# Third expert's up weights asked for right behind the output stage, spreading products of the last two experts behind the first expert's products

## The chip, the cores and the metric

The kernel runs on one core of a Trainium2 chip. A core has five engines with programs of their own: TensorE (PE, matrix products; PEld is its weight load), VectorE (DVE), ScalarE (ACT), GpSimd (POOL) and SyncE (SP). They meet only at semaphores. Sixteen DMA engines carry the transfers that SP, ACT and POOL ask for, each on its own queue: q1 is SP's, q10 ACT's, q0 POOL's. The metric is the device time of one execution in microseconds (us).

## The reference

One step of a decoder layer for 512 prompt tokens and 64 sample tokens, 576 rows of 1024 numbers:

```python
h = x + merged @ w_out                      # after three gated branches
h = h + hier_moe(rmsnorm(h, norm2_g), ...)  # what this case is about
y = rmsnorm(h, final_g)

def hier_moe(x, ...):                       # 4 groups of 8 experts, 512 hidden columns
    group  = argmax(softmax(x @ rg_w + rg_b))
    w_exp  = normalised top 2 of softmax(x @ re_w[group] + re_b[group])
    for each of the 32 experts:
        hidden = silu(x @ e_wg) * (x @ e_wu)
        out   += (hidden * weight of this expert for this token) @ e_wd
```

Each expert has a gate, an up and a down matrix of 2 MiB each in float32, 201 MB for all 32.

## The kernel before

The branches and the output product come first, with float32 products built from a high and a low part. In the last part, the mixture of experts, each token is sent to its two experts alone: every expert has a list of up to 64 tokens.

**Routing.** When the last output product is added to `h`, PE turns the rows and makes the logits (L691, L698), with the router's weights `wr` and biases `rb`, which SP had loaded long before. DVE turns logits into expert numbers, places in the lists (`il`, step "lists", L1003) and, for the last two experts, a spreading matrix `wcol` (step "weights", L1029). ACT meanwhile scales the rows (L888) and stores them to HBM as `normed_tokens` in five transfers on its own queue (L891), which count the semaphore `x2_stored` up to 80.

**Gathers.** POOL waits for `x2_stored` at 80 and then for "lists". It fetches the tokens of expert 0 by an indirect DMA (L1117, `gather(0)`), writes zeros to the output rows of the last two experts by two more (L1122, semaphore `cleared`), waits until both have landed, and only then gathers for experts 1 and 2. Later gathers follow PE's use of the two buffers `xg`.

**Experts on PE.** The order is written out by hand in `moe_pe`: `turn_in(0)` transposes the gathered rows (L803); then for each expert e come `gate_up(e)` (32 products of gate and up, L670 and L671; steps ("gh", e) after the first half and ("gu", e) after the second), `turn_in(e + 1)`, `down(e - 1)` (L677) and `turn_h(e)` (L832). DVE copies the turned tokens out of PSUM (`xs`, L1034) and multiplies the hidden halves (`h2`, L1052). ACT computes the Silu (L905). Between the routing steps PE runs `idle_products` (L665), which write a bank that nobody reads.

**Spreading products.** The last two experts' outputs aren't scattered through HBM but spread to token rows by PE at the end. Their matrix `wsel` is made early: 20 small products per expert (L796, 40 matmul instructions) from `wcol` into banks 6, 4 and 5, and three copies by ACT (L898, L899). Before, this stands ahead of `turn_in(0)`, with eight idle products behind it. `down(0)`, which writes bank 4, waits for the copies.

**Weights.** SP's program `moe_sp` loads matrix n of expert e (0 gate, 1 up, 2 down) in two halves of 1 MiB with `load(e, n)` (L619) into nine slots in turn, three experts' worth. The slots lie over tensors of earlier stages. `load(2, 1)` goes to slot 7, which covers the bytes of `wr` and `rb`, so it waits for the step "lg", at which both have been read, and for `x2_stored` (L630, L631). `load(2, 2)` goes to slot 8, over the routing's small tiles; it waits for "weights" and for the gathers of experts 0 and 1 (L633 to L635). From expert 3 on a load waits for the products that free its slot:

```python
            load(2, 2)
            for e in range(3, EX + 1):
                if e < EX:
                    for f in range(2):
                        pe_m.wait(sp, ("gu" if f else "gh", e - 3))
                        load(e, 0, (f,))
                        load(e, 1, (f,))
```

SP issues in program order, so nothing of expert 3 is asked for before `load(2, 2)`.

Of the kernel before, what the change touches and what calls it, by code (L numbers as in the profile page):

```python
# [24 lines left out]
ACT = mybir.ActivationFunctionType  # L25
AX = mybir.AxisListType
F32 = mybir.dt.float32
# [5 lines left out]
KD = D // 128  # L33
SEQ = 512
DB, DS = 8, 8
NS = DB * DS
NT = SEQ + NS
W = 512
NB = W // 128
TILES = [(128 * t, 128) for t in range(SEQ // 128)] + [(SEQ, NS)]  # L40
# [9 lines left out]
NG, NE = 4, 8  # L50
EX = NG * NE
# [106 lines left out]
def build(nc, x_prompt, x_sample, state_rwkv_S, state_rwkv_shift, cache_mem_k, cache_mem_v, mem_prompt,  # L158
# [6 lines left out]
    with ctx:  # L165
# [9 lines left out]
        def sb(name, shape, dtype=F32, at=None):  # L175
            n = 4
            for s in shape[1:]:
                n *= s
            return nc.alloc_sbuf_tensor_at(name, shape, dtype, offset=place(n) if at is None else at)
# [5 lines left out]
        psum = [banks8[:, b, :] for b in range(8)]  # L185
# [18 lines left out]
        ident = sb("ident", [128, 128])  # L204
# [3 lines left out]
        late_at = cursor[0]  # L208
# [16 lines left out]
        wh_at, spare_at = place(24576), place(24576)  # L225
# [114 lines left out]
        slots = [sb(f"slot{n}", [128, 4096], F32, at) for n, at in enumerate(slot_at)]  # L340

        x2 = sb("x2", [128, 5, D], F32, z3 + 36864)
        wr = sb("wr", [128, KD, NG + EX], F32, spare_at + 22528)
        rb = sb("rb", [128, NG + EX], F32, spare_at + 23680)
        hT = sb("hT", [128, 2, 4, 128], F32, z + 18432)
        sqj = sb("sqj", [128, 512], F32, z + 23040)
        iota_i = sb("iota_i", [128, CAP], I32, z + 25344)
# [47 lines left out]
        wsel = sb("wsel", [128, 2, NT], F32, late_at)  # L395
# [12 lines left out]
        lg = route_tile("lg", [128, 5, NG + EX])  # L408
# [205 lines left out]
        def moe_sp(sp):  # L614

            def load(e, n, halves=(0, 1)):
                slot = (3 * e + n) % NSLOT
                for f in halves:
                    sp.dma_start(slots[slot][:, 2048 * f:2048 * f + 2048], (wgu[n] if n < 2 else wdn)[e][:, f, :]).then_inc(eslot_loaded[slot][f], 16)  # L619

            for n in range(3):
                load(0, n)
            sp.dma_start(fgb[:, :], final_g.rearrange("(a d) -> a d", a=1).to_broadcast([128, D])).then_inc(fg_loaded, 16)
            sp.wait_ge(unit_used, len(units) - 1)
            for n in range(2):
                load(1, n)
            sp.wait_ge(unit_used, len(units))
            load(1, 2)
            load(2, 0)
            dve_t.wait(sp, "lg")  # L630
            sp.wait_ge(x2_stored, 80)  # L631
            load(2, 1)
            dve_t.wait(sp, "weights")  # L633
            for n in range(2):
                sp.wait_ge(gathered[n], 16)  # L635
# [7 lines that stand above are left out]
                if e > 3:  # L643
                    pe_m.wait(sp, ("d", e - 4))
                    load(e - 1, 2)
            pe_m.wait(sp, ("d", EX - 3))
            for n in range(2):
                sp.wait_ge(scattered[n], 16 * (EX // 2 - 1))
            sp.wait_ge(cleared, 32)
            general_sp(sp)  # L650

            for t, (t0, tn) in enumerate(TILES):
                for k in range(2):
                    sp.dma_start(yb[t][0:tn, D * k:D * k + D], y_d.rearrange("(n k) d -> n k d", k=2)[t0:t0 + tn, k, :])\
                        .then_inc(yb_loaded[t][k], 16)
            for t in range(4):
                dve_f.wait(sp, ("y", t))
                sp.dma_start(y_prompt[0, 128 * t:128 * t + 128, :], h[:, t, :]).then_inc(stored, 16)
            dve_f.wait(sp, ("y", 4))
            sp.dma_start(y_sample.rearrange("b t d -> (b t) d"), h[0:NS, 4, :]).then_inc(stored, 16)  # L660
            sp.wait_ge(stored, 16 * (6 + NB + 5))

        def idle_products(pe, bank, n):
            for _ in range(n):
                pe.matmul(psum[bank][:, 0:128], ones[:, :], before[:, :], start=True, stop=True)  # L665
# [104 lines left out]
        def moe_pe(pe):  # L770
# [17 lines left out]
                    mm = pe.matmul(psum[6][p:p + 64, 0:2 * EX], place1[0:tn, n, :], row1[0:tn, n, :, :], start=(n == 0), stop=(n == 9))  # L788
            pe_t.done(mm, "lists")
            idle_products(pe, 7, 16)  # L790
            dve_t.wait(pe, "weights")
            for i in range(2):
                for t, (_, tn) in enumerate(TILES):
                    to = psum[6 - 2 * i][:, 128 * t:128 * t + tn] if t < 4 else psum[5][:, 64 * i:64 * i + 64]
                    for p in (0, 64):
                        mm = pe.matmul(to[p:p + 64, :], wcol[0:tn, 5 * i + t, :], ident[0:tn, 0:tn], start=True, stop=True)  # L796
            pe_t.done(mm, "weights")
            idle_products(pe, 7, 8)

            def turn_in(e):  # L800
                pe.wait_ge(gathered[e % 2], 16 * (e // 2 + 1))
# [4 lines left out]
            def gate_up(e):  # L806
                dve_e.wait(pe, ("xs", e))
                if e >= 2:
                    dve_e.wait(pe, ("h", e - 2))
                for f in range(2):  # L810
                    for n in range(2):
                        pe.wait_ge(eslot_loaded[(3 * e + n) % NSLOT][f], 16 * ((3 * e + n) // NSLOT + 1))
                    mm = expert_in(pe, psum[e % 2], xs[e % 2], slots[3 * e % NSLOT], slots[(3 * e + 1) % NSLOT], range(4 * f, 4 * f + 4))
                    pe_m.done(mm, ("gu" if f else "gh", e))
# [35 lines left out]
            for e in range(EX + 1):  # L850
                if e == EX - 1:
                    dve_e.wait(pe, ("xs", e))
                    mix_h(0)
                    mix_h(1)
                if e < EX:
                    gate_up(e)
                if e + 1 < EX:
                    dve_e.wait(pe, ("xs", e))
                    turn_in(e + 1)
                if e:  # L860
                    down(e - 1)
                if e < EX:
                    turn_h(e)
# [18 lines left out]
        def moe_act(act, seq):  # L882
            dve_t.wait(act, "ms")
            act_t.done(act.activation(rstd[:, 0:5], ssq[:, 0:5], ACT.Sqrt), "root")
            dve_t.wait(act, "rstd")
            dve_o.wait(act, ("h", OUTS - 1, 4))
            for t, (t0, tn) in enumerate(TILES):
                act_t.done(act.activation(x2[0:tn, t, :], h[0:tn, t, :], ACT.Identity, scale=rstd[0:tn, t:t + 1]), ("x2", t))  # L888
            for t, (t0, tn) in enumerate(TILES):
                act_t.wait(act, ("x2", t))  # L890
                act.dma_start(xn2_d[t0:t0 + tn, :], x2[0:tn, t, :]).then_inc(x2_stored, 16)  # L891
            dve_t.wait(act, "dg")
            act_t.done(act.activation(pex[:, :, :], pex[:, :, :], ACT.Exp), "exp_g")
            dve_t.wait(act, "de")
            act_t.done(act.activation(pg[:, 3, :], pg[:, 3, :], ACT.Exp), "exp_e")
            pe_t.wait(act, "weights")
            for i in range(2):
                act.activation(wsel[:, i, 0:SEQ], psum[6 - 2 * i][:, :], ACT.Copy)  # L898
            act_t.done(act.activation(wsel[:, :, SEQ:NT], psum[5][:, 0:2 * NS].rearrange("p (i n) -> p i n", i=2), ACT.Copy), "weights")  # L899

            for e in range(EX):
                pe_m.wait(act, ("gu", e))
                if e >= 1:
                    dve_e.wait(act, ("h", e - 1))
                act_e.done(act.activation(sg[:, :], psum[e % 2][64:128, :], ACT.Silu), ("silu", e))  # L905
            general_act(act)

            act.activation(rstd[:, 5:6], ones[:, 0:1], ACT.Sqrt)

            def scaled(t):  # L910
                tn = TILES[t][1]
                act.wait_ge(yb_loaded[t][0], 16)
                act_f.done(act.activation(yb[t][0:tn, 0:D], yb[t][0:tn, 0:D], ACT.Identity, scale=c12[0:tn, 0, t:t + 1]), ("scaled", t))

            scaled(0)
            scaled(1)
            for t, (_, tn) in enumerate(TILES):
                if t < 3:
                    scaled(t + 2)
                dve_f.wait(act, ("sum", t))  # L920
                if t >= 1:
                    act_f.wait(act, ("sq", t - 1))
                act_f.done(act.activation(sqx[0:tn, :], h[0:tn, t, :], ACT.Square, accum_out=ssq[0:tn, t:t + 1]), ("sq", t))
                act_f.wait(act, ("sq", t))
                act_f.done(act.activation(rstd[0:tn, t:t + 1], ssq[0:tn, t:t + 1], ACT.Sqrt, bias=rstd[0:tn, 6:7], scale=1.0 / D),
                           ("root", t))
# [2216 lines left out]
```

## Time and profile before

| what | value |
|---|---|
| median of 3 runs | 1274.1 us (1273.21 to 1274.55) |
| profiled execution, its own time | 1273.13 us |
| its span in the trace | 1271.0 us |
| PE busy (share of the span) | 1176.8 us (93%) |
| DVE, ACT, POOL busy | 452.2, 322.7, 93.1 us |
| chain that ended last, by engine | PE 66%, DMA 19%, DVE 6%, SP's queue 6% |
| bytes moved by DMA | 283.18 MB, 223 GB/s over the span |

The busy times are means over stages with different limits. The change lies between 741 us, where the output product ends, and about 800 us, where the experts run in a steady rhythm, so the stretches there have to be read by themselves. All times below are microseconds from the start of the span.

### The profile page before, as it was taken

To read this page: it belongs to the slowest core of one execution; us is meant where nothing else is said; L and a number is where in the kernel's file an instruction comes from. 1 tells how busy PE (TensorE), PEld (TensorE's weight loads), DVE (VectorE), ACT (ScalarE), POOL (GpSimd) and SP (SyncE) were. 2 spreads that over 40 slices of the span, in tenths; PEclk is the share of its full clock that TensorE was granted. 3 is DMA by queue.
4 is the path that set the end of the run, shared out by engine and by line. 5 is a ranking of instruction groups with operands and counts; after the bars stand their busy time and mean duration, and the time that the engine had idled before them with its cause. 6 is when DMAs were issued, how large, how long until landed. Compare 5 with 4: busy or idle time off the path is not lost.

```text
span 1271.0 us, 22247 instructions
## 1 busy us (share of the span) xinstructions
PE 1176.8 (93%) x9742; PEld 851.4 (67%) x9742; DVE 452.2 (36%) x814; ACT 322.7 (25%) x568; POOL 93.1 (7%) x132
## 2 busy tenths in 40 slices
PE   8999899999999999999999998999888887888885
PEld 7889789898898789999998884333333332333331
DVE  5347856553464453333334142121111111111116
ACT  5454333444315452322323231000000000000004
POOL 2100000001000100000000002111111111111100
PEclk9999999999999999999999999999999999999998
DMA  8210103202324822232236488999999999999995
GB/s 244 68 34 2 35 14 82 82 2 72 133 67 127 248 84 76 82 93 75 77 115 223 163 314 318 419 419 417 419 419 420 419 420 419 420 419 419 420 419 215
DMA packets 113419, 283.18 MB, mean 223 GB/s; under 512 B 23779, under 2 KB 71093, under 8 KB 88746
## 3 DMA queue, kind: packets, MB, share of 16 engines
q1 hardware_dynamic: 107546, 269.93, 56.0%
q0 software_dynamic: 5120, 9.46, 2.0%
q10 hardware_dynamic: 656, 2.36, 0.5%
q8 instruction: 78, 1.28, 0.4%
q14 instruction: 19, 0.16, 0.0%
HBM read 273.44 MB, written 15.60 MB: 227 GB/s over the span
## 4 chain that ended last, share of the span: by engine, by line
PE 66%; DMA 19%; DVE 6%; SPq 6%; issue 1%; ACT 1%; DVEq 0%; ACTq 0%
DMA slot<-in_e_wu_dram 18%; PE bank L1465 7%; PE bank L670 7%; PE bank L1398 6%; PE bank L1400 6%; PE bank L1399 6%; SPq L619 6%; PE bank L677 4%; PE bank L1525 2%; PE bank L1526 2%; PE bank L1527 2%; PE bank L1684 1%; PE bank L1638 1%; PE bank L1695 1%; PE bank L1577 1%
## 5 line engine op out<-in xcount | busy, mean ns | idle before, releaser
L670 PE MATMUL bank<-slot,xs 128*64 128x512 f32 x512 | 248.3, 634 | 60.8 <-DMA slot<-in_e_wu_dram 59.9
L671 PE MATMUL bank<-slot,xs 128*64 128x512 f32 x512 | 249.4, 637 | 0.0
L670 PEld LDWEIGHTS bank<-slot,xs 128*64 128x64 f32 x512 | 69.8, 145 | 204.5 <-issue 201.4
L1034 DVE TENSOR_TENSOR xs<-bank,g2x 128x512 f32<-128x512 f32 x32 | 22.1, 691 | 315.6 <-PE bank L803 315.6
L1398 PE MATMUL bank<-xnh,wh 128*128 128x256 f32 (+1 forms) x448 | 133.1, 297 | 0.6 <-DVE mt L3029 0.6
L1400 PE MATMUL bank<-xnh,low 128*128 128x256 f32 (+1 forms) x448 | 132.6, 296 | 0.0
L1399 PE MATMUL bank<-xnl,wh 128*128 128x256 f32 (+1 forms) x448 | 132.6, 296 | 0.0
L905 ACT ACTIVATE sg<-bank 64x512 f32<-64x512 f32 x32 | 19.0, 593 | 444.2 <-PE bank L671 444.2
L2581 DVE TENSOR_TENSOR low<-ring,wh 128x1536 fp32r<-128x1536 f32 (+1 forms) x45 | 89.9, 2005 | 78.2 <-ACT wh L2220 71.1
L677 PE MATMUL bank<-slot,ht 128*64 128x512 f32 x512 | 116.9, 598 | 0.5 <-DVE ht L1062 0.5
L1398 PEld LDWEIGHTS bank<-xnh,wh 128*128 128x128 f32 x448 | 85.0, 190 | 1.3 <-issue 1.2
L1399 PEld LDWEIGHTS bank<-xnl,wh 128*128 128x128 f32 x448 | 85.0, 190 | 0.0
L1400 PEld LDWEIGHTS bank<-xnh,low 128*128 128x128 f32 x448 | 85.0, 190 | 0.0
L2220 ACT ACTIVATE wh<-ring 128x1536 fp32r<-128x1536 f32 (+1 forms) x45 | 75.4, 1682 | 34.7 <-PE bank L1460 25.1
L677 PEld LDWEIGHTS bank<-slot,ht 128*64 128x64 f32 x512 | 34.0, 136 | 59.7 <-issue 53.0
L1525 PE MATMUL bank<-xnh,wh 128*128 128x256 f32 (+1 forms) x224 | 68.7, 307 | 1.3 <-DVE low L2581 0.7
L671 PEld LDWEIGHTS bank<-slot,xs 128*64 128x64 f32 x512 | 69.8, 145 | 0.0
L1526 PE MATMUL bank<-xnl,wh 128*128 128x256 f32 (+1 forms) x224 | 66.9, 299 | 0.0
L1527 PE MATMUL bank<-xnh,low 128*128 128x256 f32 (+1 forms) x224 | 66.9, 299 | 0.0
L1131 POOL DMA_INDIRECT expert_outputs<-yo,il x30 | 30.5, 1018 | 375.9 <-DVE ht L1062 375.9
L1398 PE MATMUL bank<-oh,wh 128*128 128x256 f32 (+1 forms) x192 | 56.9, 296 | 0.0
L1399 PE MATMUL bank<-ol,wh 128*128 128x256 f32 (+1 forms) x192 | 56.8, 296 | 0.0
(529 smaller groups left out, 2096.5 us busy)
## 6 DMA issues: line engine op xcount, KB each, us to landing
slot<-in_e_wg_dram SPq DMA_DIRECT2D x64, 1024.0 KB, 27.7
slot<-in_e_wu_dram SPq DMA_DIRECT2D x64, 1024.0 KB, 27.8
slot<-in_e_wd_dram SPq DMA_DIRECT2D x64, 1024.0 KB, 28.2
ring<-in_w_in_dram SPq DMA_DIRECT2D x13, 1024.0 KB, 5.4
ring<-in_w_in_dram SPq DMA_DIRECT2D x24, 512.0 KB, 4.3
ring<-in_w_branch_dram SPq DMA_DIRECT2D x24, 256.0 KB, 4.8
kvs<-in_cache_mem_k_dram SPq DMA_DIRECT2D x8, 512.0 KB, 5.7
kvs<-in_cache_mem_v_dram SPq DMA_DIRECT2D x8, 512.0 KB, 5.9
```

The costliest lines, as they stand in the source:

```text
L619: sp.dma_start(slots[slot][:, 2048 * f:2048 * f + 2048], (wgu[n] if n < 2 else wdn)[e][:, f, :]).then_inc(eslot_loaded[slot][f], 16)
L670: pe.matmul(out[64:128, :], tok, wg[:, FF * k:FF * k + FF], start=(k == 0), stop=(k == KD - 1))
L671: mm = pe.matmul(out[0:64, :], tok, wu[:, FF * k:FF * k + FF], start=(k == 0), stop=(k == KD - 1))
L677: mm = pe.matmul(out[64 * c:64 * c + 64, :], hidden[:, f, :], wd[:, D * f + 512 * c:D * f + 512 * c + 512], start=(f == 0), stop=(f == 3))
L1398: pe.matmul(part, w_h, xh_(k, cols), start=(k == 0), stop=False)
L1399: pe.matmul(part, w_h, xl_(k, cols), start=False, stop=False)
L1400: mm = pe.matmul(part, w_l, xh_(k, cols), start=False, stop=(k == nk - 1))
L1465: mm = pe.matmul(bank[0:tn, :], x_, w_, start=a, stop=z_)
L1525: pe.matmul(part, whi[:, w_], xnh[:, k, cols], start=(k == 0), stop=False)
L1526: pe.matmul(part, whi[:, w_], xnl[:, k, cols], start=False, stop=False)
L1527: mm = pe.matmul(part, wlo[:, w_], xnh[:, k, cols], start=False, stop=(k == KD - 1))
L2581: dve.tensor_tensor(unit_low(u), unit_raw(u), unit_high(u).bitcast(F32), ALU.subtract)\
```

## The change

Four edits, which belong together:

- `wr` and `rb` move from the end of the spare region to `late_at`, over constants of earlier stages. Slot 7 no longer covers them.
- SP no longer waits for "lg" and `x2_stored` ahead of `load(2, 1)`; the two halves are issued right behind `load(2, 0)`. The waits ahead of `load(2, 2)` stay.
- The 40 spreading products become the function `late_weights`, called behind `gate_up(0)` and ahead of `turn_in(1)`. The eight idle products behind them are dropped.
- ACT's wait and its three copies to `wsel` move behind the Silu of expert 0.

```diff
-        wr = sb("wr", [128, KD, NG + EX], F32, spare_at + 22528)
-        rb = sb("rb", [128, NG + EX], F32, spare_at + 23680)
+        wr = sb("wr", [128, KD, NG + EX], F32, late_at)
+        rb = sb("rb", [128, NG + EX], F32, late_at + 1152)
...
             load(2, 0)
-            dve_t.wait(sp, "lg")
-            sp.wait_ge(x2_stored, 80)
             load(2, 1)
             dve_t.wait(sp, "weights")
...
             idle_products(pe, 7, 16)
-            dve_t.wait(pe, "weights")
-            for i in range(2):
...
-            pe_t.done(mm, "weights")
-            idle_products(pe, 7, 8)
+            def late_weights():
+                dve_t.wait(pe, "weights")
+                for i in range(2):
...
+                pe_t.done(mm, "weights")
...
                 if e < EX:
                     gate_up(e)
+                if e == 0:
+                    late_weights()
                 if e + 1 < EX:
...
-            pe_t.wait(act, "weights")
-            for i in range(2):
-                act.activation(wsel[:, i, 0:SEQ], psum[6 - 2 * i][:, :], ACT.Copy)
...
                 act_e.done(act.activation(sg[:, :], psum[e % 2][64:128, :], ACT.Silu), ("silu", e))
+                if e == 0:
+                    pe_t.wait(act, "weights")
+                    for i in range(2):
+                        act.activation(wsel[:, i, 0:SEQ], psum[6 - 2 * i][:, :], ACT.Copy)
...
```

## Rows read from the trace of the kernel before

**Rows 1.** Busy time by stretch: PE, PEld, DVE, ACT, POOL, then PEclk, DMA share, GB/s.

```profile
800.00:820.00 20.00, 20.00 (x97) 7.30 (x93) 3.76 (x7) 1.19 (x2) 2.04 (x2) 1.00 1.02 419
...
1200.00:1220.00 20.00, 16.61 (x78) 6.49 (x76) 2.31 (x4) 1.01 (x2) 1.02 (x1) 1.00 1.01 419
```

**Rows 2.** The chain that ended last, in order of time: start, us, what.

```profile
1187.73 28.02 DMA slot<-in_e_wu_dram
...
1215.89 0.61 PE bank L670
```

**Rows 3.** Timeline of SP's queue, 742 to 776 us: start, us, line, operation.

```profile
742.53 1.13 SPq L619 DMA_DIRECT2D slot<-in_e_wg_dram  x2
761.28 0.80 SPq L619 DMA_DIRECT2D slot<-in_e_wu_dram  x2
774.80 0.80 SPq L619 DMA_DIRECT2D slot<-in_e_wd_dram  x2
```

**Rows 4.** What SP's queue waited for, 730 to 780 us: total, times, longest.

```profile
SPq L631 <- DMA normed_tokens<-x: 17.6, 1, 17.6
SPq L635 <- DMA xg<-normed_tokens,il: 12.6, 1, 12.6
```

**Rows 5.** Busy time by stretch of 2 us, columns as in rows 1.

```profile
760.00:762.00 2.00, 1.56 (x39) 1.30 (x38) 0.62 (x3) 0.00 (x0) 0.00 (x0) 1.00 0.03 12
...
770.00:772.00 2.00, 2.00 (x19) 2.00 (x20) 0.00 (x0) 1.98 (x4) 0.55 (x1) 1.00 0.01 2
```

**Rows 6.** DMA queues from 742 to 761 us: packets, MB, share of 16 engines.

```profile
q1 hardware_dynamic: 576, 4.19, 58.4%
q10 hardware_dynamic: 656, 2.36, 30.4%
```

**Rows 7.** DMA queues from 752 to 754 us.

```profile
q1 hardware_dynamic: 67, 0.52, 67.3%
q10 hardware_dynamic: 68, 0.28, 33.8%
```

**Rows 8.** Timeline of DVE, 762 to 768 us.

```profile
762.70 0.28 DVE L1003 SCALAR_TENSOR_TENSOR il<-bank,half_row,empty 128x64 int32<-128x64 f32 x1
```

**Rows 9.** Timeline of POOL, 763 to 773 us, with the idle time before.

```profile
763.96 1.25 POOL L1117 DMA_INDIRECT xg<-normed_tokens,il  x1 [18.76 <-DVE pg L1008]
...
766.84 1.26 POOL L1122 DMA_INDIRECT expert_outputs<-xg,il  x1 [0.31 <-issue]
771.45 1.05 POOL L1117 DMA_INDIRECT xg<-normed_tokens,il  x1 [3.35 <-DMA expert_outputs<-xg,il]
```

**Rows 10.** The two zero writes of L1122: time from issue to landing.

```profile
DMA to landing us min/median/max: 3.8/3.9/3.9
```

**Rows 11.** DMA issues from 771 to 772.6 us: count, us to landing.

```profile
xg<-normed_tokens,il POOLq DMA_INDIRECT x1, 3.3
```

**Rows 12.** Timeline of PE, 762 to 772 us.

```profile
762.25 3.84 PE L665 MATMUL bank<-before,ones 128*128 128x128 f32 x32
767.29 2.64 PE L796 MATMUL bank<-ident,wcol 128*64 128x128 f32 x40 [1.20 <-DVE wcol L1029]
...
771.75 0.64 PE L803 MATMUL bank<-ident,xg 128*128 128x128 f32 x4
```

**Rows 13.** Timeline of ACT, 769 to 773 us.

```profile
769.98 1.09 ACT L898 ACTIVATE wsel<-bank 128x512 f32<-128x512 f32 x2 [6.22 <-PE bank L796]
...
771.26 1.28 ACT L905 ACT_TABLE_LOAD   x1
```

**Rows 14.** The chain in order of time, first and second expert's products.

```profile
773.83 0.42 PE bank L670
...
784.06 0.85 PE bank L670
```

**Rows 15.** Busy time by stretch of 1 us, columns as in rows 1.

```profile
781.00:782.00 1.00, 0.00 (x0) 0.00 (x0) 1.00 (x2) 0.00 (x0) 0.28 (x1) 1.00 1.01 426
...
784.00:785.00 1.00, 1.00 (x6) 0.32 (x4) 0.00 (x0) 0.00 (x0) 0.00 (x0) 0.50 0.97 410
```

More of the change, by code:

```diff
@@ L790, in moe_pe @@
             idle_products(pe, 7, 16)
-            dve_t.wait(pe, "weights")
-            for i in range(2):
[L793 to L796, printed above, removed]
-            pe_t.done(mm, "weights")
-            idle_products(pe, 7, 8)
+            def late_weights():
+                dve_t.wait(pe, "weights")
+                for i in range(2):
+                    for t, (_, tn) in enumerate(TILES):
+                        to = psum[6 - 2 * i][:, 128 * t:128 * t + tn] if t < 4 else psum[5][:, 64 * i:64 * i + 64]
+                        for p in (0, 64):
+                            mm = pe.matmul(to[p:p + 64, :], wcol[0:tn, 5 * i + t, :], ident[0:tn, 0:tn], start=True, stop=True)
+                pe_t.done(mm, "weights")
             def turn_in(e):
@@ L895, in moe_act @@
             act_t.done(act.activation(pg[:, 3, :], pg[:, 3, :], ACT.Exp), "exp_e")
-            pe_t.wait(act, "weights")
-            for i in range(2):
-                act.activation(wsel[:, i, 0:SEQ], psum[6 - 2 * i][:, :], ACT.Copy)
-            act_t.done(act.activation(wsel[:, :, SEQ:NT], psum[5][:, 0:2 * NS].rearrange("p (i n) -> p i n", i=2), ACT.Copy), "weights")
             for e in range(EX):
@@ L905, in moe_act @@
                 act_e.done(act.activation(sg[:, :], psum[e % 2][64:128, :], ACT.Silu), ("silu", e))
+                if e == 0:
+                    pe_t.wait(act, "weights")
+                    for i in range(2):
+                        act.activation(wsel[:, i, 0:SEQ], psum[6 - 2 * i][:, :], ACT.Copy)
+                    act_t.done(act.activation(wsel[:, :, SEQ:NT], psum[5][:, 0:2 * NS].rearrange("p (i n) -> p i n", i=2), ACT.Copy), "weights")
             general_act(act)
```

## Prediction

> **What bounds the kernel now.** I read the busy times by stretch first. In the expert part the DMA share stays at 1.01 or 1.02 and the rate near 419 GB/s in all 23 stretches of 20 us from 780 to 1240 us, of which the rows show the second and the last but one [rows 1]. PE is full at 800 us and has gaps at 1200 us: it eats the lead of weights loaded ahead of it, and from then on works at the weights' pace. The chain in order of time says the same: a half of an up matrix, in flight for 28.02 us, lands at 1215.75, and the product that needs it starts at 1215.89 [rows 2]. What follows is a fixed tail. So the end is set by the time from which the weights' queue is never empty again, plus the bytes behind that time at 419 GB/s. A microsecond of PE, DVE or ACT counts only if it moves that time.
>
> Which time is it? SP's timeline shows the weights asked for at 742.53 (gate, expert 2), 761.28 (up, expert 2), 774.80 (down, expert 2) [rows 3], and those of expert 3 come behind in program order. The stretches of 2 us around them show a DMA share of 0.03 at 760 and 0.01 at 770 [rows 5]: both times the queue had run dry. Only with the issue at 774.80 does it stay full. SP's waits tell what held each: the store of the normed tokens until 761.28 (17.6 us), and a gather until 774.80 (12.6 us) [rows 4]. The second is `gathered[1]`: expert 1's gather starts at 771.45 [rows 9] and takes 3.3 us to land [rows 11], which gives 774.75.
>
> Whatever is loaded before 774.80 is thus long landed by then, in both kernels. **Asking for the up weights at 743.7 (742.53 + 1.13) in place of 761.28 is worth nothing by itself: the bytes leave one idle stretch and open a longer one behind it. The change is worth what it does to the landing of expert 1's gather.**
>
> **The change, part by part.**
>
> *The up weights, 17.6 us earlier.* They are two halves of 1 MiB, 2.10 MB, and at 419 GB/s take 5.0 us. In their new place they are asked for by 744.5, behind the 4.19 MB of weights and ahead of the five stores of normed tokens, 2.36 MB on ACT's queue, that the trace has from 742 to 761 [rows 6]. Those two kept the 16 engines for 58.4% and 30.4% of these 19 us, 16.9 us in all, and at 760 to 762 nothing is left [rows 5]. So it is one stretch of work without holes, and 5.0 us more of it ends 5.0 us later, whoever comes last. The stores come last: while both queues have work, the weights get 67.3% of the engines' time and the stores 33.8%, 0.52 MB against 0.28 [rows 7]. At that ratio the weights added finish ahead of the stores. `x2_stored` therefore goes from 761.3 to 766.3. Bounds: 0, if the stores kept their pace, and 5.5.
>
> The Trainium skill, "DMA: Bandwidth & Descriptors", section "Queues, rings and completion order", says that each DMA engine goes round-robin between the queues for which it has work, a whole packet at a time. It speaks against this change, as a store does not pass loads on another queue but shares the engines with them. The trace agrees that they share, though at 2 to 1 in time. What equal turns would give is the first rival.
>
> *The gathers.* POOL waits for `x2_stored` and for "lists". Before, "lists" is the later one: the instruction ends at 762.98 [rows 8], and `gather(0)` starts at 763.96, 0.98 later [rows 9]. So there is a cover of 1.7 us (761.3 to 762.98), and 5.0 us of delay goes 3.3 us past it. `gather(0)` starts near 767.2. Behind it on POOL queue the two zero writes, the second 2.88 us after (766.84 - 763.96), then the wait for their landing, then expert 1's gather. The zero writes took 3.8 and 3.9 us to land [rows 10], beside the last of the up weights. With those gone from that stretch I expect something between this and the 3.3 us that a gather takes on idle engines [rows 11], at most 1.0 us less. Expert 1's gather then starts 2.3 to 3.3 us later than 771.45, lands as much later, and moves the issue at 774.80 as much. The middle with a small gain is 2.6.
>
> *The spreading products.* Taken from in front of `turn_in(0)`: 2.64 us of products [rows 12] and eight idle products behind them. Neither is ahead of the loads in SP's program, so this is worth nothing at 774.80. It lets `turn_in(0)`, at 771.75 before, start when `gather(0)` lands, at 767.2 + 3.3 = 770.5. In the new place the 2.64 us stand between ("gu", 0) and `turn_in(1)`, and everything of PE behind them comes about 2.6 us later. The work that hides this is the lead of weights: behind the issue near 777.4 stand 2.1 MB of expert 2 and, as ("gh", 0) and ("gu", 0) come, 4.2 MB of expert 3, 15.0 us of transfers, to about 793.5. The next loads are asked for at ("gh", 1), and need a microsecond to start. Cover gone, each microsecond of ("gh", 1) past 792.5 counts in full.
>
> *PE's clock.* With the products and the idle products gone, PE rests from 766.1 (762.25 + 3.84 [rows 12]) to 770.5. The trace shows what a rest can do: after PE had stood still at 781 to 782, the granted clock at 784 is 0.50, the 1.2 GHz level of 2.4 [rows 15], and a pair of products takes 0.85 us in place of 0.42 [rows 14]. Here four such pairs would cost 1.7 us, all sixteen of an expert 6.9. I take 1.7. Now the second pair starts 2.1 us after the turn (771.75 [rows 12] to 773.83 [rows 14]) and 15 pairs end at 780.1; then it is 770.5 + 2.1 + 15 x 0.42 + 1.7 = 780.6. From there to the second pair of expert 1 it is now 4.0 us (784.06 [rows 14]); with the 2.64 us of late products and seven more pairs (2.9 us at full speed, 6.0 at half) ("gh", 1) comes at 790.1 to 793.2, where the queue needs it by 792.5. The cover holds, with little over.
>
> *ACT.* The copies to `wsel`, two at 1.09 us together and a small one [rows 13], follow expert 0's Silu. `down(0)`, behind all of `gate_up(1)`, waits for them, some 7 us later. If a table had to be loaded around them, it is 1.28 us each way [rows 13], and still hidden. Nothing. *Addresses of `wr` and `rb`*, and SP's two waits: no instruction more or less that takes time.
>
> **Sum.** Delay of the stores 5.0, less POOL's cover 1.7, less 0.7 for faster zero writes: +2.6 us at 774.80, passed on one to one to 1215.75 and the end. The profiled execution's own time, 1273.13 (span 1271.0 and 2.1 around it), becomes 1275.7. The median of the runs shown lies 1.0 above it, so 1274.1 becomes 1276.7, that is 0.2% more. A measurement of this kernel can tell from no change about 0.2%, 2.55 us: the forecast sits on the edge.
>
> **Rivals.**
>
> *The stores keep their pace.* If each queue got half the engines' time while both have work, the stores, at most 2.36 MB from 752 on [rows 6, 7], would at 0.21 MB per us be through by 763.2, about when "lists" is there. POOL would start as now, the zero writes would be free of the up weights, and expert 1's gather would come up to 1.0 us earlier: 1273.1, and no more, since "lists" holds it. For it: a store's packet is half a weight's, which may be an accident of the stretch. Against it: 67 to 34 [rows 7]. It decides if `x2_stored` comes by 763.
>
> *Nothing happens.* With a sharing in between, the delay of the stores is about the 1.7 us that POOL has to spare, and the issue at 774.80 stays: 1274.1.
>
> *PE starves the queue.* If the rest brings the lower clock for the whole of the first expert, 6.9 us in place of 1.7, then ("gu", 0) comes at 785.8, and the same steps behind it bring ("gh", 1) at 795.3 to 798.4. The queue would stand dry for 3 to 6 us beside the 2.6: 1280 to 1283. It decides from ("gh", 1) later than 792.5. For it: the margin is 2 us and less, and the rest, 4.4 us, is longer than the one that made the clock fall at 784. Against it: at 784 to 787 only four pairs are slow.
>
> **How the numbers follow.** The delayed chain: 0.58, with 1275.5 to 1278 as its own range (2.3 to 3.3, with half a microsecond of spread between runs and up to 1 us less if the stores lose less). Stores keep their pace: 0.15. Nothing: 0.10. Starved: 0.11. Something that I don't see and that gains: 0.06. The likeliest gives 1276.7. The range takes in the first three cases and the start of the fourth: 1273.0 to 1280.0. The first case falls half and half on both sides of 0.2%: slower 0.29 + 0.11 = 0.40; within 0.2%: 0.29 + 0.15 + 0.10 = 0.54; faster 0.06.
>
> **What would show it.** SP issues expert 2's up weights near 743.7 with no wait. POOL's first gather starts near 767.2 with a wait that ends with the stores; at 764 the first rival holds. The down weights of expert 2 are asked for near 777.4, and from 766 to 778 the engines carry little but gathers. From there to 1240 the rate is 419 GB/s in every stretch; a stretch near 793 with less is starvation. `turn_in(0)` starts near 770.5, L796 stands behind L671. The prediction is wrong if the end doesn't move with the issue of expert 2's down weights, or if something else than expert 1's gather releases that.

## The result and the profile after

The changed kernel takes 1276.67 us, the median of 20 runs, and the kernel before, run beside it, 1273.91 (20 runs). The ratio is 1.0024 with a 95% interval of 1.0014 to 1.0033: 0.14 to 0.33% slower, with the middle at 3.1 us. In the second comparison (run e10 below) the ratio is 1.0021 (1.0011 to 1.0031).

The profiled execution took 1274.45 us, with a span of 1272.3. That is the fastest of the 20 runs, 1.3 us above the profiled execution of before, so this one trace shows less than the median. What it does not show comes up in e2 and e10.

SP's queue, from its timeline (it answers to [rows 3]):

```profile
743.61 1.12 SPq L619 DMA_DIRECT2D slot<-in_e_wu_dram  x2
776.39 0.81 SPq L619 DMA_DIRECT2D slot<-in_e_wd_dram  x2
```

and what it waited for [rows 4]:

```profile
SPq L633 <- DMA xg<-normed_tokens,il: 31.6, 1, 31.6
```

The up weights leave 17.7 us earlier, with no wait, and the down weights behind them leave 1.6 us later. The wait for the gather, 12.6 us before, is now 31.6: the time won at the one load is waited out at the next.

The timeline of POOL [rows 9] shows where the 1.6 us come from:

```profile
766.67 1.25 POOL L1117 DMA_INDIRECT xg<-normed_tokens,il  x1 [21.52 <-DVE wcol L1029]
...
769.56 0.99 POOL L1122 DMA_INDIRECT expert_outputs<-xg,il  x1 [0.31 <-issue]
773.05 1.04 POOL L1117 DMA_INDIRECT xg<-normed_tokens,il  x1 [2.50 <-DMA expert_outputs<-xg,il]
```

The first gather starts 2.7 us later, and the gather of expert 1 1.6 us later. The releaser named on the first line, a DVE instruction of step "weights", is a guess by nearness in time, as POOL's program doesn't wait for it. "lists", which POOL does wait for, ended at 762.35, and what else it waits for are the stores (e3 below shows both at once). From 756 to 758 us the queues still share the engines as in [rows 7]:

```profile
q1 hardware_dynamic: 72, 0.58, 68.6%
q10 hardware_dynamic: 67, 0.27, 33.3%
```

In the kernel before, the stores by then had them almost to themselves:

```profile
q10 hardware_dynamic: 230, 0.82, 100.2%
q1 hardware_dynamic: 4, 0.02, 2.0%
```

The zero writes found the engines empty, and landed faster [rows 10]:

```profile
DMA to landing us min/median/max: 2.4/2.5/2.7
```

PE [rows 12] rests for 4.57 us until the first gather has landed:

```profile
761.62 3.84 PE L663 MATMUL bank<-before,ones 128*128 128x128 f32 x32
770.03 0.81 PE L801 MATMUL bank<-ident,xg 128*128 128x128 f32 x4 [4.57 <-DMA xg<-normed_tokens,il]
771.62 1.12 PE L668 MATMUL bank<-slot,xs 128*64 128x512 f32 x1 [0.79 <-DVE xs L1034]
...
777.54 0.59 PE L668 MATMUL bank<-slot,xs 128*64 128x512 f32 x1
```

and the stretches show the price of the rest in the third column from the right, the granted clock, and the rate of the transfers in the last (columns as in [rows 1]):

```profile
766.00:768.00 2.00, 0.00 (x0) 0.00 (x0) 0.61 (x1) 0.00 (x0) 1.25 (x1) 1.00 0.00 0
...
774.00:776.00 2.00, 2.00 (x8) 0.53 (x6) 0.00 (x0) 0.00 (x0) 1.10 (x2) 0.50 0.25 76
776.00:778.00 2.00, 2.00 (x10) 0.59 (x8) 0.00 (x0) 0.00 (x0) 0.00 (x0) 0.65 0.61 146
778.00:780.00 2.00, 2.00 (x12) 0.67 (x10) 0.00 (x0) 0.00 (x0) 0.00 (x0) 1.00 0.90 365
...
792.00:794.00 2.00, 2.00 (x12) 0.62 (x7) 0.00 (x0) 0.21 (x1) 0.00 (x0) 1.00 1.00 389
```

The first expert's products run at 1.2 GHz until about 777. The transfer queue is empty around 766, where the early up weights have left nothing, and has only gathers and the two zero writes until 776. From 780 on it is full, and nearly so at 792 too (389 GB/s), where a starved queue would have shown. The chain in order of time has the delay at its end [rows 2]:

```profile
776.16 0.85 PE bank L668
777.01 0.69 PE bank L668
777.70 0.43 PE bank L668
...
781.57 2.42 PE bank L795 x40
...
1189.08 27.98 DMA slot<-in_e_wu_dram
1217.19 0.61 PE bank L668
```

The half of an up matrix that landed at 1215.75 now lands at 1217.06, 1.3 us later, and the span is 1.3 us longer. The first part of this chain runs over PE's products and not over SP's down weights. It can't tell which of the two sets the end, because a load that stands in the queue is booked in it as in flight (27.98 us for 1.05 MB, which at 419 GB/s take 2.5). e1 can.

**A measure that holds between executions.** The first 740 us are the same work in every kernel here, yet the issue of expert 1's down weights, which ends them, lies between 741.1 and 745.0 us in the profiles. So spans are compared behind that issue below ("behind"): before 1271.0 - 741.69 = 529.3 us, changed 1272.3 - 741.63 = 530.7. "Down" is the issue of expert 2's down weights, behind the same point: 33.1 before, 34.8 changed.

### The profile page after: what moved, and what is told of

Its sections match the earlier page's. It is cut to its first block, busy times and chain, and to the rows that moved or that the text cites. A ratio compares the mean times of both kernels' runs of the same rounds, so it can differ in the third digit from the quotient of the medians.

```text
span 1272.3 us, 22214 instructions
## 1 busy us (share of the span) xinstructions
PE 1177.4 (93%) x9726; PEld 851.7 (67%) x9726; DVE 452.0 (36%) x814; ACT 323.0 (25%) x568; POOL 93.5 (7%) x132
## 4 chain that ended last, share of the span: by engine, by line
PE 67%; DMA 19%; DVE 6%; SPq 5%; ACT 1%; issue 1%; DVEq 0%; ACTq 0%
DMA slot<-in_e_wu_dram 18%; PE bank L668 7%; PE bank L1465 7%; PE bank L1398 6%; PE bank L1400 6%; PE bank L1399 6%; SPq L619 5%; PE bank L675 4%; PE bank L1525 2%; PE bank L1526 2%; PE bank L1527 2%; PE bank L1684 1%; PE bank L1638 1%; PE bank L801 1%; PE bank L1695 1%
```

## The experiments

Each was timed beside the kernel before: e1 to e4 together on one chip, e5 to e8 on a second and e9 and e10 on a third. Each has one profile.

| run | ratio (95%) | behind, us | down, us |
|---|---|---|---|
| before | 1 | 529.3 | 33.1 |
| the change | 1.0024 (1.0014 to 1.0033) | 530.7 | 34.8 |
| e1, early up weights alone | 1.0011 (1.0000 to 1.0022) | 531.8 | 35.6 |
| e2, spreading products alone | 1.0012 (0.9998 to 1.0025) | 530.4 | 32.9 |
| e3, the change, one half early | 1.0006 (0.9992 to 1.0020) | 530.5 | 33.1 |
| e4, the change, zero writes last | 1.0022 (1.0008 to 1.0035) | 532.1 | 30.7 |
| e5, the change, PE kept busy | 1.0020 (1.0009 to 1.0031) | 531.5 | 35.3 |
| e6, e2 with PE kept busy | 1.0005 (0.9997 to 1.0014) | 529.6 | 32.7 |
| e7, before, zero writes last | 0.9982 (0.9969 to 0.9996) | 527.3 | 29.5 |
| e8, e7 with PE filled | 0.9982 (0.9970 to 0.9993) | 526.1 | 28.8 |
| e9, e8 with early up weights | 0.9985 (0.9977 to 0.9994) | 526.8 | 29.9 |
| e10, the change again | 1.0021 (1.0011 to 1.0031) | 531.4 | 35.0 |

**e1: the early up weights alone.** On the kernel before:

```diff
-        wr = sb("wr", [128, KD, NG + EX], F32, spare_at + 22528)
+        wr = sb("wr", [128, KD, NG + EX], F32, late_at)
...
-            dve_t.wait(sp, "lg")
-            sp.wait_ge(x2_stored, 80)
             load(2, 1)
```

> Only the early up weights and the moved router weights; the spreading products stay in front of the first expert. Theory (the stores of the normed tokens come 4 to 5 us later and take the gathers with them): expert 2's down weights asked for at 776 to 777 in place of 774.8, POOL's first gather at 766.5 to 767, time +1.3 to +2.8 us, as the whole change. Rival (PE rests cold behind the moved spreading products and starves the weights' queue): this run has no such rest, so no change against before, within 0.5 us.

The ratio's middle is 1.4 us. In the profile the gather and the down weights come later, though PE's products stand in the order in which they stood and the clock stays up behind 770. (`wr` and `rb` move too. They do in e2 as well, where the down weights come as before, so the move by itself delays nothing there.) POOL's first gather, from its timeline:

```profile
768.28 1.25 POOL L1115 DMA_INDIRECT xg<-normed_tokens,il  x1 [22.38 <-DVE wcol L1027]
```

and SP's down weights, from SP's:

```profile
777.99 0.80 SPq L619 DMA_DIRECT2D slot<-in_e_wd_dram  x2
...
786.82 0.33 SPq L619 DMA_DIRECT2D slot<-in_e_wg_dram  x1
```

The last line is the load that the first half of expert 1's products releases. Before, it was:

```profile
788.32 0.33 SPq L619 DMA_DIRECT2D slot<-in_e_wg_dram  x1
```

Behind the issue at 742.39 the gather starts 25.9 us later, where before it was 22.3 (763.96 - 741.69), and the down weights are asked for 2.5 us later than before. The stretch behind is 2.5 us longer: one to one. PE can't be what made it so, as its products here are ahead: the load that they release is asked for 44.4 us behind the issue, where before it was 46.6. The rival said no change, and the profile speaks against it; the ratio alone, whose interval begins at 1.0000, doesn't rule it out.

**e2: the spreading products alone.** The change, with the up weights held for the stores:

```diff
             load(2, 0)
+            sp.wait_ge(x2_stored, 80)
             load(2, 1)
```

> Only the spreading products moved behind the first expert; the up weights wait for the stores as before. Theory: down weights of expert 2 asked for at 774.8, time within 0.5 us of before, although the first expert's products run at the lower clock. Rival (starved queue): +1.3 to +2.8 us, with a stretch near 791 us below 400 GB/s.

Here the rival has its place. The down weights are asked for as before (32.9), and still the stretch behind is 1.1 us longer in the profile. The ratio has its middle at 1.5 us, which its interval does not quite tell from nothing. The stretches, and SP's load that the first half of expert 1's products releases, show why:

```profile
790.00:792.00 2.00, 2.00 (x10) 0.62 (x8) 0.00 (x0) 0.00 (x0) 0.00 (x0) 0.88 1.00 399
792.00:794.00 2.00, 2.00 (x12) 0.67 (x10) 0.00 (x0) 0.00 (x0) 0.00 (x0) 1.00 0.72 168
794.00:796.00 2.00, 2.00 (x12) 0.62 (x9) 0.00 (x0) 0.17 (x1) 0.00 (x0) 1.00 0.85 356
```

```profile
792.40 0.33 SPq L619 DMA_DIRECT2D slot<-in_e_wg_dram  x1
```

The products come when the queue is running out, and the rate is back at 442 GB/s only at 794.5, 2.1 us behind the load's issue. Against 420 GB/s the last two stretches lack 1.2 and 0.3 us of transfer time; such stretches are called holes below. My theory of the time, that the delayed gathers are all of it, doesn't hold for this execution.

**e3: half of the dose.**

```diff
             load(2, 0)
-            load(2, 1)
+            load(2, 1, (0,))
+            sp.wait_ge(x2_stored, 80)
+            load(2, 1, (1,))
```

> The whole change, but only one of the two halves of the up weights is asked for early, the other waits for the stores: half of the dose. Theory: the stores end 2.3 us later in place of 4.6, which is past the cover of about 1 us by 1.3 us, and the second half then lies beside the gathers as before; down weights asked for at 775 to 776, time +0.3 to +1.3 us. Rival (starved queue): no dependence on the dose, +1.3 to +2.8.

Here SP waits for the stores too, with the second half, so that its timeline shows when they end, and POOL's shows the gather behind them:

```profile
765.98 0.33 SPq L619 DMA_DIRECT2D slot<-in_e_wu_dram  x1
```

```profile
766.89 1.25 POOL L1119 DMA_INDIRECT xg<-normed_tokens,il  x1 [19.26 <-DVE c L1018]
```

The stores end 21.9 us behind the issue of expert 1's down weights, where before it was 19.6: 2.3 us later for half of the bytes, as expected. Of this POOL's cover takes 1.7 or so: the first gather starts 0.9 us behind the stores and 0.5 us later than before (22.8 against 22.3). The wait for the zero writes behind it is shorter, and the down weights are asked for at 33.1 us, not at all later, though I had expected up to 1.2 us. So the delay depends on the bytes in front of the stores, and the cover is real. The span behind is 1.2 us longer all the same, with a low rate near 795:

```profile
794.00:796.00 2.00, 2.00 (x14) 0.78 (x12) 0.00 (x0) 0.59 (x1) 0.00 (x0) 1.00 0.81 242
```

This is again the starved queue. The ratio can't be told from 1.

**e4: the zero writes behind expert 1's gather.** The changed kernel, with zeros from the tile `yg`, which POOL clears after the stores:

```diff
             gather(0)
+            gather(1)
+            zeroed = pool.memset(yg[:, :], 0.0)
+            zeroed.then_inc(yg_clear, 1)
+            pool.wait_ge(yg_clear, 1)
             for e in (EX - 2, EX - 1):
-                pool.indirect_dma_start(y_rows, bass.IndirectOffsetOnAxis(il[:, 1, e:e + 1].bitcast(U32), 0), xg[1][:, :], None,
+                pool.indirect_dma_start(y_rows, bass.IndirectOffsetOnAxis(il[:, 1, e:e + 1].bitcast(U32), 0), yg[:, :], None,
...
-            pool.wait_ge(cleared, 32)
-            for e in (1, 2):
-                gather(e)
+            gather(2)
```

> The whole change, and the two zero writes go behind expert 1's gather, from a zeroed tile of their own (yg). Theory: expert 1's gather starts at 768.0 in place of 773.05, and the down weights are asked for at 771.3 in place of 776.4; the time falls by 3 to 5 us against the changed kernel, to 1 to 3 us below before, less if the first expert's products, at 778 for their first half, then come too late for the queue (5 MB end at 777.5). Rival: if something else than expert 1's gather held the down weights, no change.

Expert 1's gather did hold the down weights, which now are asked for 4.1 us earlier than in the changed kernel (30.7 against 34.8). But the time did not fall, and behind the common point it is 1.4 us longer than in the change's profile. The queue, filled earlier, ran dry earlier, as the first experts' products came no sooner:

```profile
780.00:782.00 2.00, 2.00 (x12) 0.70 (x10) 0.00 (x0) 0.00 (x0) 0.00 (x0) 1.00 0.85 303
782.00:784.00 2.00, 2.00 (x12) 0.65 (x10) 0.00 (x0) 0.00 (x0) 0.00 (x0) 1.00 0.89 334
...
790.00:792.00 2.00, 2.00 (x8) 0.55 (x6) 0.00 (x0) 0.00 (x0) 0.00 (x0) 0.50 1.04 438
792.00:794.00 2.00, 2.00 (x10) 0.62 (x8) 0.00 (x0) 0.00 (x0) 0.00 (x0) 0.66 0.36 137
794.00:796.00 2.00, 2.00 (x12) 0.64 (x10) 0.00 (x0) 0.00 (x0) 0.00 (x0) 1.00 0.23 49
```

The stretches from 792 to 796 lack 3.1 us, those from 780 to 784 another 1.0, so that the 4.1 us are gone; what made it 1.4 us longer still is not shown. Over the 12 runs of this kernel the time goes with the mean granted clock: the four runs at 0.974 took 1274.28 to 1275.08 us, the three at 0.970 took 1279.01 to 1279.35 (one at 0.973 took 1279.32). That doesn't single out the first expert's clock: in e5, where PE is kept busy there, the run at 0.970 is the slowest too, with 1280.27.

**e5 and e6: PE kept busy.** Thirty-six idle products in place of 16, so that PE works until the gather lands, in the changed kernel (e5) and in e2 (e6):

```diff
-            idle_products(pe, 7, 16)
+            idle_products(pe, 7, 36)
             def late_weights():
```

> The whole change, with 36 idle products in place of 16 behind the lists, so that PE works until the first gather lands near 770 us and the clock stays at its upper level. Theory now (two causes, each with about half: the stores that come later, and a first expert at the lower clock that in some executions starves the weights' queue near 793 us): the second is gone, the first stays; down weights asked for at 776 to 777, no stretch below 400 GB/s behind 780, mean clock back at 0.978, time +1.3 us against before in place of +2.8. Rival (the delayed gathers alone): no gain from this, +2.8.

> Only the spreading products moved, as in the second run, with the same 36 idle products. Theory of two causes: neither is left, within 0.7 us of before, 1.5 us under the run without them; no stretch below 400 GB/s near 793. Rival (the late products' own 2.6 us are what starves the queue, not the clock): +1.0 to +1.6 as without the idle products.

In e5 the clock stays at 1.00 from 770 past 800 us, and no stretch of 2 us from 781 to 900 is below 400 GB/s, as expected. Where the change's second profile (e10) has its hole, e5 has none:

```profile
792.00:794.00 2.00, 2.00 (x12) 1.04 (x12) 1.06 (x2) 0.59 (x1) 0.00 (x0) 1.00 1.06 442
```

The spans agree with the down weights alone (both 2.2 us longer). But the ratio is 1.0020, 2.5 us and not the 1.3 that I expected, and does not differ from the change's. In the profile the stores ended later, and the delay of the gathers by itself was 2.2 us, in place of 1.6 in the change's profile; that it is so in most runs is not shown.

In e6 the ratio has its middle at 1.0005, with 0.3 us behind, as expected, though not for want of holes: ahead of `turn_h(0)` PE rests for 1.37 us, as it does in the kernel before, the clock is 0.50 at 786, and 792 to 796 still has stretches of 352 and 365 GB/s. The hole is shorter than in e2, not gone. The intervals of e2 and e6 overlap, so the ratios don't tell the clock from the late products as its cause.

e5 and e6 differ in one thing alone, when the up weights are asked for, and were timed together. Their means are 1276.6 us (12 runs) and 1274.7 us (11 runs), 1.9 us apart with a 95% interval of 0.5 to 3.2. This is the clearest measure here of what the early up weights cost.

**e7 and e8: the kernel before with the zero writes last.** e7 is e4's edit on the kernel before. e8 fills PE besides:

```diff
             pe_t.done(mm, "weights")
-            idle_products(pe, 7, 8)
+            idle_products(pe, 7, 2)
...
                     turn_in(e + 1)
+                if e == 0:
+                    idle_products(pe, 7, 6)
```

> The kernel before, with the zero writes behind expert 1's gather and nothing else changed. Theory: expert 1's gather starts near 765.5, the down weights are asked for at 770 to 771 in place of 774.8, the products stay where they are, so that the queue has holes of 1 to 3 us near 777 and 788; time 1 to 3 us below before. If the end were set by the products of the first experts alone, no change.

> As the run before it, with two idle products in place of eight ahead of the first expert and six behind the second turn, so that PE starts when the first gather lands and has no rest ahead of expert 1. Theory: the holes near 777 and 788 close, no low clock at 783, time 2.5 to 4.5 us below before. If the products don't matter, as e7.

Both are faster than before, by 2.3 us at the middle of the ratio (intervals from 0.04 to 0.31%). The down weights come 3.7 and 4.3 us earlier; of this 2.0 and 3.2 us reach the end of the profiled executions. SP's timeline of e7:

```profile
761.01 0.80 SPq L620 DMA_DIRECT2D slot<-in_e_wu_dram  x2
770.58 0.80 SPq L620 DMA_DIRECT2D slot<-in_e_wd_dram  x2
```

Of the 3.7 us that e7 gains at the issue 1.2 are lost in a hole near 788, as expected; the one near 777 is small (387 GB/s).

```profile
788.00:790.00 2.00, 2.00 (x13) 0.57 (x9) 0.00 (x0) 0.00 (x0) 0.00 (x0) 1.00 0.68 178
```

In e8 the clock stays up, and the queue full, through the first expert. From 790 to 794 the rate is lower here too, by 0.6 us in all:

```profile
776.00:778.00 2.00, 2.00 (x12) 0.72 (x10) 0.00 (x0) 0.00 (x0) 0.16 (x1) 1.00 0.99 418
778.00:780.00 2.00, 2.00 (x12) 0.70 (x10) 0.00 (x0) 0.00 (x0) 0.00 (x0) 1.00 1.00 422
...
790.00:792.00 2.00, 2.00 (x11) 0.56 (x8) 0.00 (x0) 0.01 (x1) 0.00 (x0) 1.00 1.09 344
```

The filling shows in the profiles by 1.2 us, and not in the ratio, which is the same for both (the medians have e7 the faster one, 1270.58 us of 8 runs against 1272.81 of 12). For e8 I had expected 2.5 to 4.5 us: the profile's 3.2 lie in that, the ratio's 2.3 below it.

**e9: the early up weights on the better version.** e1's edit on e8.

> The version with the zero writes last and PE filled, and on it the early up weights alone (with the moved router weights). Theory: the stores end 3 to 4 us later, POOL's first gather starts 25 to 26 us behind the issue of expert 1's down weights in place of 22.3, expert 2's down weights are asked for at 30.5 to 31.5 us behind it in place of 28.8, and the time is 1.5 to 2.7 us above the version without the early loads. Rival (early weights only hurt through the zero writes, which are now out of the way): no difference to the version without.

The first gather starts 25.0 us behind the issue, as early as I had thought possible, the down weights at 29.9, 1.0 later than in e8 and less than expected, and the stretch behind is 0.7 us longer. The ratios, 0.9985 and 0.9982, can't be told apart, and my 1.5 to 2.7 us missed. With the zero writes out of the way, expert 1's gather is issued right behind expert 0's, on engines that the early loads have left empty, where it lands in 3.3 us; in e8 it took 5.5 beside the up weights. So of the first gather's 3.3 us of delay all but 1.0 are made good.

**e10: the change again.**

> The changed kernel once more, for a second profiled execution and a second comparison. Theory: ratio 1.001 to 1.003; expert 2's down weights asked for 34.5 to 35.8 us behind the issue of expert 1's in place of 33.1; if the granted clock is low for longer than in the first profile, a stretch below 400 GB/s some 50 us behind that issue, and a longer span. Rival (one delay of the gathers and nothing else): the same rate near 420 in all of them, and a difference of the spans behind that issue equal to the delay of the down weights.

The second profile, with 1275.79 us against a median of 1275.81, is nearer to the middle of its runs. The down weights come 1.9 us later, and the stretch behind is 2.1 us longer. The clock is low a second time, and the rate has a small hole:

```profile
787.00:789.00 2.00, 2.00 (x8) 0.71 (x9) 0.43 (x1) 0.00 (x0) 0.00 (x0) 0.63 0.98 414
789.00:791.00 2.00, 2.00 (x8) 0.50 (x6) 0.00 (x0) 0.00 (x0) 0.00 (x0) 0.52 1.06 434
...
793.00:795.00 2.00, 2.00 (x12) 0.72 (x10) 0.00 (x0) 0.00 (x0) 0.00 (x0) 1.00 1.01 332
```

At 332 GB/s this stretch lacks 0.4 us; the engines' share is 1.01 in it, so only the rate shows it. The second low clock follows PE's wait for `h` ahead of `turn_h(0)`:

```profile
786.48 0.69 PE L830 MATMUL bank<-ident,h 64*128 64x64 f32 x4 [1.37 <-DVE h L1052]
```

In the first profile of the same kernel PE waits there just as long, the clock stays up, and nothing was lost:

```profile
786.03 0.69 PE L830 MATMUL bank<-ident,h 64*128 64x64 f32 x4 [1.37 <-DVE h L1052]
```

```profile
788.00:790.00 2.00, 2.00 (x12) 0.71 (x10) 0.00 (x0) 0.00 (x0) 0.00 (x0) 1.00 1.03 433
```

## Why the prediction was right, and where it was not

**The bound.** Right: the time at which the transfer queue fills for good sets the end. In e1 and e5, where the queue has no hole behind it, down weights that come 2.5 and 2.2 us later make the stretch behind 2.5 and 2.2 us longer. In e7 and e8 earlier ones make it shorter. It is the bound only as long as PE's products release the next loads in time: in e4 the down weights come 2.5 us earlier than before, and the stretch behind is 2.8 us longer.

**Early up weights are worth nothing by themselves, and cost through the stores.** Right. e1 has the cost alone, e5 against e6 has it at 1.9 us, and in e3 half of the bytes delay the stores half as much and the down weights not at all. The stores' delay was forecast at 5.0 us: POOL's first gather, with the 0.98 us of [rows 9] taken off, puts their end at 765.7 in the first profile, 4.4 later. Behind the common point the four profiles with both halves early and the old order of the gathers have 4.5 (the change), 4.6 (e10), 5.0 (e5) and 5.3 (e1).

**The gathers.** The cover of 1.7 us held. The term of the zero writes was mis-sized: I took 0.7 us off for writes on empty engines, and expert 1's gather followed the second one after 3.49 us (773.05 - 769.56) in place of 4.61 (771.45 - 766.84), which is 1.1. So the first profile has 4.4 - 1.7 - 1.1 = 1.6 us at the down weights, where the sum said 5.0 - 1.7 - 0.7 = 2.6; the second has 1.9. Over the same four profiles it is 1.6 to 2.5 us.

**"The cover holds, with little over."** This is the weakest step. Two of its terms were too small. The low clock was to cost four pairs and 1.7 us; in the first profile it took seven (771.62 to 777.54, 2.9 us more than seven pairs at 0.43), and ("gu", 0) came at 781.6, not 780.6. And a load was to need a microsecond to start; in e2 the full rate was back 2.1 us behind its issue. The forecast of ("gh", 1), 790.1 to 793.2, was met near both ends: SP asks for the loads that it releases at 790.35 in the first profile, where the queue stayed full, and at 792.49 in the second, where it did not quite. With the spreading products moved and the up weights late (e2) it plainly did not. The rival that I gave 0.11 is therefore a part of the result in some executions, as a hole of nothing and of 0.4 us in the two profiles of the change and of 1.5 in e2, not the 3 to 6 that I priced.

**The total, and luck in it.** The medians differ by 2.8 us, and the sum said 2.6. But behind the common point the two profiles of the change are only 1.4 and 2.1 us longer, so this agreement is not shown to come from the terms of the sum. The median execution may have a longer delay of the gathers, as the profiles of e1 and e5 have (2.5 and 2.2), or a larger hole, as e2's has. To that extent the total is right by luck.

**How much is whose** in the median can't be settled from these runs: e1 and e2 have 1.4 and 1.5 us at their middles, e5 and e6 2.5 and 0.6, and each interval is over 2 us wide. What e5 against e6 shows is that the early up weights are a part of it; that the moved spreading products cost anything by themselves is seen in e2's profile, and no ratio shows it.

**The first rival**, stores that keep their pace, fell: in the changed kernel the shares are 2 to 1 at 756 to 758 us still, and the stores end 4.4 us later.

## What to carry to other kernels

In a stage that a queue of transfers bounds, loading earlier pays only if it moves the last time at which the queue runs dry. Find what releases that issue and follow it back; here it was a gather behind two zero writes that nobody needed yet, and moving those (e7) gave what the early load did not. A load put in front of a store on another queue delays whoever waits for the store. And work taken from in front of a wait leaves the engine resting there: here PE's rest grew to 4.57 us, its clock fell, and the 2.9 us that this cost came out of the time that the queue had to spare. Compare several executions before pricing such a cost, as two profiles of one kernel differed by 0.4 us of hole.

## What the runs showed of the hardware

- After rests of PE of 3.23 to 5.90 us ahead of the first expert (e3, e2, e10, the change, e4, in this order) the granted clock was 0.50, which is 1.2 GHz of 2.4, in all five profiles. In the change it stayed low until about 777, though PE had been working since 770. With PE kept busy (e5) it did not fall there.
- A much shorter rest can bring the clock down too, but doesn't always. Ahead of `turn_h(0)` PE waits 1.37 us for `h` in ten of the twelve profiles. In seven of them (before, e2, e3, e4, e6, e7, e10) the clock is 0.50 within 2 us, in three (the change's first, e1, e5) it stays at 1.00. The changed kernel has one profile of each kind.
- The same program's first 740 us took up to 3.9 us more in one profiled execution than in another (741.1 to 745.0), which is more than any gain or loss against the kernel before that is measured here.
- The indirect zero writes landed in 2.4 to 2.7 us on empty engines, and in 3.8 to 3.9 beside a load (before). The second of them took 7.7 and 7.4 us beside the down weights (e4, e9).
